# A two-layer decoder trunk on eight cores: the first projection in phases, head 0 left unscaled in its banks, later sums of squares, row-tiled scores, a new order of the first level stage

### Which function is being tuned?

```python
# layer A
xn = rms_norm(h, pre_norm_g[0]);  z = xn @ a_w_in            # q, f, i, gate, mem q, mem gate
log_f = log(lb + (1 - lb) * sigmoid(f));  k = (1 - lb) * sigmoid(-f);  q = silu(q)
S_t = diag(f_t) S_{t-1} + k_t v_t^T;  o_t = S_t^T q_t         # per head, then norm and silu gate
h = h + rms_norm(concat(o_main, o_mem) @ a_w_out, post_norm_g[0])
# layer B
k_sh, v_sh = rms_norm(h, kv_norm_g) @ w_kv_shared            # k with rotary
p = softmax([q @ k_sh^T / 8 (window 128), sink]);  o = p @ v_sh
h = h + rms_norm(concat(o * silu(g), o_mem * silu(g_mem)) @ b_w_out, post_norm_g[1])
```

### Which lines change?

- The first projection runs in phases from block 1 on: six matmuls w_hi by x_hi, six w_hi by x_lo, six w_lo by x_hi, each group waiting only for what it reads. The sums come in block 7, ahead of its last six.
- The weight unit of a pair of x blocks is loaded and split ahead of the second block of the pair; pre_col is loaded by SP, first, where ScalarE issued it before. WARM is 24.
- Head 0's banks are copied unscaled into FE (f_first), and scaled there when R is ready (s_f0).
- The work of ScalarE and VectorE on heads 0 to 3 and units 4 to 15 is written out in a new order, and so is that of the level stage of these heads, with the steps of TensorE in which turns and levels stand.
- The two additional slots lie elsewhere (A3), and come into use from unit 54 on, once the g jobs are done. Units 60 and 61 are split ahead of the residual's norm, and the turns of window 1 stand in the last out0 job. KTB, MQB and SM get other places.
- scores(ch, m) is four matmuls of 64 rows by 256 columns into two banks, two for each half of the rows; the keys are held once (KTS), and the masks read one bank each.

```diff
-WIDER = 60
-WARM = 14
+WIDER = 54
+WARM = 24
...
         def slot_free(eng, u):
             if before(u) is None:
-                eng.wait_ge(s_job, JOB["out0"] + 4)
+                eng.wait_ge(s_job, JOB["g"] + 4)
...
             for k in range(1, KB):
                 u = UNIT["f0"] + k // 2
+                parts = [(h, half, slice(h * P, (h + 1) * P)) for h in range(3) for half in range(2)]
+                wh, wl = w_hi[slot(u)][:, k % 2, :], w_lo[slot(u)][:, k % 2, :]
+                pe.wait_ge(s_w_hi, u + 1)
+                pe.wait_ge(s_xhi, k + 1)
+                for h, half, c in parts:
+                    mm(f_bank(h, half), wh[:, c], xhi[half][:, k, :], start=False, stop=False)
+                pe.wait_ge(s_xlo, k + 1)
+                for h, half, c in parts:
+                    mm(f_bank(h, half), wh[:, c], xlo[half][:, k, :], start=False, stop=False)
+                if k == KB - 1:
+                    sums()
                 split(pe, u)
-                pe.wait_ge(s_xlo, k + 1)
-                if k == KB - 2:
-                    sums()
-                for h in range(3):
...
+                for h, half, c in parts:
+                    ins = mm(f_bank(h, half), wl[:, c], xhi[half][:, k, :], start=False, stop=(k == KB - 1))
...
-            q_job(0, {4: [kd_turn(0)]})
-            q_job(1, {0: [kd_turn(1)], 13: [kd_turn(2)]})
+            q_job(0, {9: [kd_turn(0)]})
+            q_job(1, {5: [kd_turn(1)], 13: [kd_turn(2)]})
...
-                         {0: [diagonal(b, 0), diagonal(b, 1)], 3: [kd_turn(4 * b + 3)], 6: [level(b, 0)]},
-                         {0: [level(b, 1)], 3: [level(b, 2)], 5: [level(b, 3)], 7: [level(b, 4)]},
-                         {2: [level(b, 5)], 4: [level(b, 6)], 6: [level(b, 7)], 7: [state(b)]})
+                         {2: levels[5], 4: levels[6], 6: levels[7], 7: [state(1)]}) if b else (
+                         {},
+                         {0: diagonals, 3: levels[0], 4: [kd_turn(3)], 6: levels[1]},
+                         {1: levels[2], 4: levels[3], 7: levels[4]},
+                         {2: levels[5], 5: levels[6], 7: levels[7] + [state(0)]})
...
             for w in (1, 0):
-                jobs([(out0_job(w, 1), win(OHI, w), win(OLO, w))], UNIT["out0"] + 6, last=(w == 0), order=LATE)
+                jobs([(out0_job(w, 1), win(OHI, w), win(OLO, w))], UNIT["out0"] + 6, last=(w == 0), order=LATE,
+                     between={} if w else {9: [h_turn(1, 0)], 10: [h_turn(1, 1)]})
-            pair("mk1", MHI, MLO, {0: [h_turn(1, 0)], 1: [h_turn(1, 1)]},
+            pair("mk1", MHI, MLO, {},
...
-                    mm(out, QT[:, ch, i, :], KTZ[:, ch].rearrange("p o k -> p (o k)"), start=True, stop=True).then_inc(s_side, 1)
+                    out = [begin(("sc", ch, m, o)) for o in range(2)]
+                    for i in range(2):
+                        for o in range(2):
+                            rows = slice(o * DH, (o + 1) * DH)
+                            ins = mm(out[o][:, i * 2 * P:(i + 1) * 2 * P], QT[rows, ch, 2 * m + i, :], KTS[rows, ch, :],
+                                     start=True, stop=True)
...
-            single("bmq", 0, {1: [s_(0, 0)], 2: [s_(0, 1)], 4: [s_(0, 2)], 5: [s_(0, 3)], 7: [bq_turn(1)]})
+            single("bmq", 0, {2: [s_(0, 0)], 5: [s_(0, 1)], 7: [bq_turn(1)]})
...
+            sp.dma_start(pre_col[:, :, :], t["pre"]).then_inc(s_pre, 16)
             sp.dma_start(x_raw[:, 0, 0:HALF], t["x0"][0, 0, :, 0, :]).then_inc(s_x_first, 16)
...
             for p in range(1, 4):
                 load_x(2 * p)
+                load(p)
                 load_x(2 * p + 1)
-                load(p)
...
-            w_high(56, 60)
+            w_high(56, 62)
             y_square(1, 1, out0_job(1, 1))
             y_scale(1)
-            w_high(60, 61)
             h_scale(1)
-            w_high(61, 63)
+            w_high(62, 63)
             h_high(1, 0)
...
+            def f_first():
+                for half in range(2):
+                    f_full(dve, 0, half)
+                    f_read(COPY(FE[0][:, half * HALF:(half + 1) * HALF], f_bank(0, half)), 0, half)
+                for half in range(2):
+                    c = slice(half * HALF, (half + 1) * HALF)
+                    dve.wait_ge(s_r, half + 1)
+                    job_taken(dve, f_job(0, half))
+                    TT(FE[0][:, c], FE[0][:, c], R[:, c], ALU.mult).then_inc(s_f0, 1)
```

More of the change, by code:

```diff
@@ L176, in build @@
         sinv = keep("sinv", [P, 16])
-        starts = [W0 + 8 * i for i in range(SLOTS)] + [W0 + 8 * SLOTS, W0 + 8 * SLOTS + 12]
+        XA = W0 + 8 * SLOTS
+        A1 = XA + 64
+        A2 = A1 + 25.25
+        A3 = A2 + 32
+        starts = [W0 + 8 * i for i in range(SLOTS)] + [A3, A3 + 8]
         w_hi = [at(f"w_hi{i}", a, [P, 2, HALF], F32R) for i, a in enumerate(starts)]
@@ L745, in work @@
                 def work():
-                    turn(("sp", ch, i), [SM[:, ch, i, o, k * P:(k + 1) * P] for o in range(2) for k in range(2)],
+                    turn(("sp", ch, i), [SM[ch][:, i, o, k * P:(k + 1) * P] for o in range(2) for k in range(2)],
                          lambda: pe.wait_ge(s_sexp, ch + 1))
@@ L1032, in _ @@
                 f_sigmoid(4 * b)
-                for i in range(4):
-                    h = 4 * b + i
-                    if b:
+                if b == 0:
+                    f_exp(1)
+                    f_log(0)
+                    f_sigmoid(1)
+                    w_high(6, 7)
+                    f_decay(0)
+                    w_high(7, 8)
+                    f_exp(2)
+                    f_log(1)
+                    w_high(8, 9)
+                    f_sigmoid(2)
+                    w_high(9, 10)
+                    f_decay(1)
+                    w_high(10, 11)
+                    kd_copy(0)
+                    f_exp(3)
+                    w_high(11, 12)
+                    f_log(2)
+                    f_sigmoid(3)
+                    f_decay(2)
+                    kd_copy(1)
+                    w_high(12, 13)
+                    q_exp(0)
+                    w_high(13, 14)
+                    q_exp(1)
+                    f_log(3)
+                    w_high(14, 15)
+                    q_sigmoid(0)
+                    q_sigmoid(1)
+                    w_high(15, 16)
+                    f_decay(3)
+                    kd_copy(2)
+                else:
+                    for h in range(4, HEADS):
@@ L1066, in _ @@
                 level(b, 0)
                 level(b, 1)
[L1068 to L1071 removed]
+                if b:
+                    kd_copy(7)
+                    v_copy(1, 0)
+                    v_copy(1, 1)
+                    level(1, 2)
+                    w_high(24, 26)
+                    level(1, 3)
+                else:
+                    level(0, 2)
+                    w_high(16, 18)
+                    v_copy(0, 0)
+                    v_copy(0, 1)
+                    kd_copy(3)
+                    level(0, 3)
@@ L1077, in _ @@
                     q_sigmoid(3)
-                w_high(16 + 8 * b, 18 + 8 * b)
-                level(b, 3)
-                level(b, 4)
                 v_copy(b, 2)
```

229 lines of the change are left out of this document (104 added, 125 removed).

### What does the profiler show before the change?

One profiled execution on the slowest core, in us unless ns is written; L12 is line 12 of the kernel. 1 busy time (PEld: TensorE's weight loads), 2 busy tenths in 40 slices (PEclk: granted clock), 3 DMA queues, 4 the chain that ended last, 5 costly groups with the idle time before them and its releaser, 6 DMA issues.

```text
span 501.2 us, 6538 instructions; the slowest of 8 cores (492.8 to 501.2 us)
## 1 busy us (share of the span) xinstructions
PE 483.4 (96%) x2432; PEld 400.6 (80%) x2432; DVE 335.6 (67%) x528; ACT 300.5 (60%) x472; POOL 56.9 (11%) x39
## 2 busy tenths in 40 slices
PE   7898998999899999999999999999999999999995
PEld 6676898888798888888888888888877777678684
DVE  2595699836745366579444364568765997788994
ACT  3674768635553444663535685784556966559972
POOL 0000000043830000057810000000000000000000
PEclk8998999999999999999999988999999998999989
DMA  6950333400130003200236554634529777746991
GB/s 195 275 171 1 122 122 120 143 0 1 37 133 1 0 1 92 77 1 1 65 118 238 188 173 144 251 128 167 174 78 325 223 223 239 249 127 200 204 268 43
DMA packets 22514, 66.64 MB, mean 133 GB/s; under 512 B 4179, under 2 KB 4563, under 8 KB 22099
## 3 DMA queue, kind: packets, MB, share of 16 engines
q1 hardware_dynamic: 22339, 66.22, 41.5%
q10 hardware_dynamic: 144, 0.01, 0.0%
HBM read 65.69 MB, written 0.52 MB: 132 GB/s over the span
## 4 chain that ended last, share of the span: by engine, by line
PE 80%; DVE 7%; DMA 5%; ACT 4%; SPq 2%; issue 2%; POOL 1%; DVEq 0%; ACTq 0%
PE Z L444 15%; PE Z L446 15%; PE Z L445 15%; PE S L422 4%; DMA w_raw<-in_a_in 4%; PE Z L465 4%; PE Z L467 4%; PE Z L466 4%; PE S L582 2%; PE S L602 2%; DVE w_lo L1361 2%; PE S L741 1%; DVE SQ L1378 1%; PE Z L802 1%; PE Z L804 1%
## 5 line engine op out<-in xcount | busy, mean ns | idle before, releaser
L1361 DVE TENSOR_TENSOR w_lo<-w_raw,w_hi 128x1024 fp32r<-128x1024 f32 x107 | 127.9, 1230 | 43.1 <-ACT w_hi L888 42.8
L888 ACT ACTIVATE w_hi<-w_raw 128x1024 fp32r<-128x1024 f32 x107 | 108.9, 1055 | 29.5 <-DMA w_raw<-in_a_in 13.8
L444 PE MATMUL Z<-w_hi,XS 128*128 128x512 f32 x192 | 78.7, 410 | 0.0
L446 PE MATMUL Z<-w_hi,XS 128*128 128x512 f32 x192 | 75.0, 391 | 0.0
L445 PE MATMUL Z<-w_lo,XS 128*128 128x512 f32 x192 | 74.9, 390 | 0.0
L1985 POOL TENSOR_TENSOR E<-E,T 128x512 f32<-128x512 f32 x14 | 24.6, 1756 | 191.7 <-ACT E L1002 191.3
L446 PEld LDWEIGHTS Z<-w_hi,XS 128*128 128x128 f32 x192 | 36.1, 188 | 7.8
L444 PEld LDWEIGHTS Z<-w_hi,XS 128*128 128x128 f32 x192 | 36.2, 188 | 7.2 <-issue 0.6
L445 PEld LDWEIGHTS Z<-w_lo,XS 128*128 128x128 f32 x192 | 36.2, 189 | 6.5 <-issue 0.2
L465 PE MATMUL Z<-XS,w_hi 128*128 128x512 f32 x80 | 32.2, 402 | 0.0
L467 PE MATMUL Z<-XS,w_lo 128*128 128x512 f32 x80 | 31.2, 390 | 0.0
(11 more groups left out here) (308 smaller groups left out, 1051.3 us busy)
## 6 DMA issues: line engine op xcount, KB each, us to landing
w_raw<-in_a_in SPq DMA_DIRECT2D x39, 512.0 KB, 3.8
w_raw<-in_b_in SPq DMA_DIRECT2D x24, 512.0 KB, 4.7
w_raw<-in_mem_kv SPq DMA_DIRECT2D x16, 512.0 KB, 4.6
w_raw<-in_a_out SPq DMA_DIRECT2D x12, 512.0 KB, 3.3
w_raw<-in_b_out SPq DMA_DIRECT2D x16, 256.0 KB, 5.3
x_raw<-in_x SPq DMA_DIRECT2D x7, 512.0 KB, 14.3
w_raw<-in_kv SPq DMA_DIRECT2D x4, 512.0 KB, 4.5
w_raw<-in_b_out SPq DMA_DIRECT2D x4, 512.0 KB, 5.6
```

The costliest lines, as they stand in the source:

```text
L444: mm(bank(j), hi(k), wh, start=(n == 0), stop=False)
L446: ins = mm(bank(j), lo(k), wh, start=False, stop=end)
L888: A(w_hi[slot(u)][:, :, :], w_raw[slot(u)][:, :, :], ACT.Copy).then_inc(s_w_hi, 1)
L1361: TT(w_lo[slot(u)][:, :, :], w_raw[slot(u)][:, :, :], w_hi[slot(u)][:, :, :].bitcast(F32), ALU.subtract)\
```

### How long did it take before?

| | us |
|---|---|
| median of the runs shown (497.26, 497.86, 501.63) | 497.86 |
| the profiled execution | 503.01 |
| its span on the slowest core (core 3) | 501.2 |
| TensorE busy in it | 483.4 (96%) |
| VectorE busy | 335.6 (67%) |
| ScalarE busy | 300.5 (60%) |
| GpSimd busy | 56.9 (11%) |

### Faster or slower?

The kernel now needs 2.8% less time.

| us | before | after |
|---|---|---|
| median of the runs compared | 499.61 (497.26 to 501.63, 4 runs) | 485.11 (484.91 to 486.71, 4 runs) |
| ratio, 95% interval | | 0.972 (0.968 to 0.976) |
| the profiled execution, its span | 503.01, 501.2 | 485.03, 483.2 |

The gain between the medians is 14.5, where the sum said 14.0 against the profiled execution and 8.9 against the median of the runs shown.

The account below looks back on a forecast made before the run. TensorE's own work was taken as the bound, 80% of the chain that ended last. Gains 6.3 + 3.5 + 1.8 + 2.4 = 14.0 off the profiled 503.01 gave 489.0 us, range 485.2 to 495.0.

Parts of the forecast that it names:

- Start, 6.3 predicted: Loads, phased first projection, warming and unscaled head 0: head 3's job at 44.7 us instead of 50.98, gain 6.3.
- (a): First 18 matmuls of core 3's first projection, partly at 1.2 GHz after a gap: 1.70 us lost.
- (b): Step to contraction block 2 of core 3's first projection, waiting for unit 1's low part: 1.98 us lost.
- (c): Core 3, 36.98 to 50.98 us: wait for VectorE's last addition and the 1.2 GHz after it, 4.09 us lost.
- No gap over 1 us after 18 us: Sign of success at the start: head 3's job at 44 to 45.5 us on every core, without such a gap.
- Orders, 3.5 predicted: New order of units 6 to 15 and levels: waits of 2.1 and 1.4 us go, gain 3.5 (0 to 4.1).
- Slots, 1.8 predicted: WIDER 54, units 60 and 61 loaded and split earlier: losses behind 381.84 us shrink, gain 1.8 (0 to 2.3).
- Row-tiled scores, 2.4 predicted: Score stage: four calls at 1.12 us replace eight matmuls at 0.86, gain 2.4 (-1.0 to 3.4).
- VectorE did not become the bound: Rival: VectorE 1 to 2 us late at units 10 to 15 and f_scale(1), giving 493.5 us; chance 0.17.
- Row groups one after another: Rival in the scores: no overlap of row groups, giving 492.4 us; chance 0.12.
- the order of loads does nothing: Rival at the start: unit 1 lands no earlier, giving 491.4 us; chance 0.07.
- The clock held lower under a denser stream: Slow-side rival: granted clock at 0.81 longer; 47 us more cancel the 8.9, 100 more give 508; chance 0.05.

Follow-up runs that it names:

- the second profile of before: The unedited kernel before, profiled once more: 499.63 us, ratio 0.9997 to its other runs.
- start_undone: Kernel after with the first projection's order, sums, loads, warming and head 0's scaling as before: 489.9 us, ratio 0.982 to the kernel before.
- copies_first: Kernel after with the low part of unit 4 behind the copies of head 0's banks instead of ahead: 485.66 us, ratio 0.970 to the kernel before.
- warm_14: Kernel after with 14 warming matmuls instead of 24: 485.69 us, ratio 0.975 to the kernel before.
- head0_scaled: Kernel after with head 0 scaled straight from its banks, no unscaled copy: 488.02 us, ratio 0.974 to the kernel before.

### Why the prediction came out as it did

**The step that failed is the base.** The sum was taken off the time of the profiled execution, 503.01 - 14.0 = 489.0, and I held that "all cores meet near 488 to 489, and the gain on the median is 8.9 us". The gain was near in its total and the start of the subtraction was not. The profiled execution held three stretches at 0.81 on core 3, 3.6 us in the median core, that the kernel doesn't have: they weren't there when it was profiled again. I saw them, priced them per microsecond, and used them only for a rival on the slow side (more such stretches). I never asked what the forecast would be if the next execution had none. From the median of all runs of before, 499.6 - 14.0 = 485.6, where 485.1 was measured. So 3.4 of the 3.9 us by which the forecast missed are the base and 0.5 the gain. The same oversight made the range end at 485.2, just above the result, and left 0.02 for anything better than the sum. Its other half is that I explained the distance from 503.01 to 497.86 by core 3's start alone, though the median is also that of a slowest core.

**That the total came out near is in part luck.** The terms were worked out for core 3. On core 3, between the second profile of before and that of after, the start gave 4.8 where 6.3 was predicted, the orders 5.4 for 3.5, the slots 3.3 for 1.8, the scores 3.0 for 2.4, and the end took 0.8 back: 15.7 for 14.0, the first term too large and the others too small. In the median core it is 11.4 in all.

**Start, 6.3 predicted.** 5.3 on core 3 against the first profile of before (50.98 to 45.71), 4.0 in the median of the cores against the second profile of before. The mechanism is as said: (a), (b) and (c) are gone, and start_undone brings them back. Mis-sized: the first matmul came at 10.28, past the 10 that I had named as a sign of error, block 2 at 18.57 and not 18.06, the projection ended at 44.8 (its last two matmuls begin at 44.34) and not at 44.35. VectorE's last addition ended at 40.8 where I had 39.2, and behind it stood a low part and the masks, so the wait for the copies is 0.75 (core 3) and 1.4 us (core 0) where I had 0.35. "No gap over 1 us after 18 us" is wrong on cores 0 (1.4) and 1 (1.2), and the job starts at 45.71 on core 3 and 45.52 on core 0, later than my 44 to 45.5, and at 43.81 and 43.56 on cores 4 and 7, earlier. That TensorE idles ahead of head 3 for the banks was named as a sign of error too, and it does. copies_first shows that this wait by itself costs nothing, warm_14 the same of the late first matmul.

**Orders, 3.5 predicted.** 3.2 in the median core. No wait for a low part over 0.3 us in the query projection, none for GpSimd, values at 81.7 (81.5 predicted), f1 at 140.9 (141). Treating the orders and the start as terms that add was right for the sum and wrong as an account: without the orders 5.6 us are left of 14.0, of which the start can hold 1.8 once slots and scores are taken off, and in the median core next to nothing of it reaches f1 (147.9 against 148.1). I had written that the slack of VectorE and ScalarE shrinks by about 3 us, and gave that no price in a term of its own.

**Slots, 1.8 predicted.** 1.7 in the median core, 3.3 on core 3, 2.7 in the median core when undone in the kernel after. Part was given back in out0, which holds the two turns now and on some cores a wait of 0.3 us for a low part.

**Row-tiled scores, 2.4 predicted.** 2.1 to 2.4 by stages. A call takes 1.28 and not 1.12, since the change of shape costs 0.42 and not 0.26. The 0.26 was read from a row that leaves out the way in: I had measured the mix from its own start. From the matmul ahead of it, as the call above is measured, the mix takes 466.15 - 463.62 - 0.455 = 2.07, which is 0.35 over its 1.72. This is the line of before, beside the earlier trace rows:

```profile
463.62 0.39 PE L446 MATMUL Z<-w_hi,BLO 128*128 128x512 f32 x1
```

Eight padded matmuls less four calls is 8 x 0.865 - 4 x 1.275 = 1.8. The rest of the stage's gain I hadn't counted: in the second profile of before the first score waits for the padded keys on five of the eight cores, 0.8 us on core 3, and no such wait stands in the kernel after:

```profile
PE S L741 <- ACT KTZ L1310: 0.8, 1, 0.8
```

The Trainium skill (TensorEngine Tiling (Array Packing), Key Properties) says that a change of tiling mode drains the engine and that different tiles run in parallel; the rows agree with both: records begin in pairs, and 0.42 us go into the way there and back.

**The rivals.** VectorE did not become the bound, but it is close: taking a low part from ahead of the first copies to behind them (copies_first) brings waits of 0.6 to 0.9 us back. Row groups one after another fell (1.28, not 1.98). That the order of loads does nothing: block 2 is no longer stalled, but no run tried the loads alone, so what they hold of the start is open. The clock held lower under a denser stream fell: 0.997 or more on every core of the profiled execution of the kernel after, with TensorE at 98% of the slowest. The Trainium skill (TensorE: Matmul & The Clock Gate, part 1, on the peak-current limiter) has the lower clock last as long as the load does; neither the second profile of before nor that of after agrees.

### What carries over to other kernels?

Before a sum is taken off a profiled execution, find what of that execution is the kernel's: price the stretches at a lower granted clock, compare with the median of the runs, and forecast from a base without them. Terms that pull the same engines forward are not independent; moving TensorE ahead pays only where the engines that feed it are reordered for it, and the parts undone one by one (4.5, 8.4, 1.3, and 2.7 for the slots) sum to 16.9, more than the whole of 14.0 on the same chip. The intervals of single ratios are about 0.4% wide to either side, 2 us, so that excess alone would prove little; the query projection of 29.5 us with the new start and the old orders, against 26.9 with both old, shows it directly. A small wait in front of one job can be free when the engine it waits for is the next to be short; one of 2 us can cost its length and a slower clock behind it.

### What did the runs show of the hardware?

- The stretches at 0.81 come in some executions of a kernel and not in others, with the same instructions: 0.82, 0.83 and 0.81 in three windows of core 3, then 1.00 in all three.
- Behind a gap of 5.7 us two fp32 sums took 3.62 us instead of 1.88, at a granted clock of 0.50. Gaps of 1.0 to 1.2 us at the start left the pitch whole, one of 2.1 did not. Ahead of head 3's job in head0_scaled gaps of 1.2 to 1.9 us left the clock at 1.00, and of four of 2.1 to 2.2 three were followed by a fall (0.57 to 0.70 over the 4 us from 48) and one was not.
- Four fp32 matmuls of 64 rows and 256 columns take 0.86 us and 0.42 for the change of shape, 1.275 and 1.285 us in the two orders of issue tried. Four of 512 columns onto 64 partitions take 1.72 and 0.35.
